# Latent attention as sixteen one-head units, with its head norm and rotation moved between the projection's slots

**Profile.** How to read it: one execution, slowest core, us unless ns; L and a number is a source line. 1 busy time by engine, 2 the same in 40 slices (tenths; PEclk the granted TensorE clock), 3 DMA queues, 4 the chain that set the end, 5 groups by cost and what they waited for, 6 DMA issues and landing times.

```text
span 2146.4 us, 38127 instructions
## 1 busy us (share of the span) xinstructions
PE 2062.6 (96%) x16492; PEld 2005.8 (93%) x16492; DVE 1428.2 (67%) x2115; ACT 1040.5 (48%) x1608; POOL 146.8 (7%) x230
## 2 busy tenths in 40 slices
PE   8999999999998999999999998679999999999999
PEld 7999999999988999999999998459999999999999
DVE  5787559886655788887787776436666555556454
ACT  5564454455644545554454455235444444555443
POOL 0005001110000011001101100200000000000000
PEclk9999999999999999999999999789999999999999
DMA  6431248874523688778868873124666444343443
GB/s 243 157 147 51 82 187 319 306 278 175 196 80 118 235 308 302 264 273 303 306 250 306 307 268 146 40 79 171 254 257 212 157 186 188 140 155 155 179 178 136
DMA packets 74388, 434.35 MB, mean 202 GB/s; under 512 B 8420, under 2 KB 8436, under 8 KB 34157
## 3 DMA queue, kind: packets, MB, share of 16 engines
q1 hardware_dynamic: 46460, 329.66, 40.3%
q0 software_dynamic: 27472, 100.69, 13.2%
q10 hardware_dynamic: 288, 1.57, 0.2%
HBM read 430.82 MB, written 1.06 MB: 201 GB/s over the span
## 4 chain that ended last, share of the span: by engine, by line
PE 88%; DVE 9%; ACT 2%; issue 1%; DMA 1%; SPq 0%; ACTq 0%; DVEq 0%
PE WRK L501 58%; PE ACC L501 28%; DVE low L1839 3%; DVE AR L1861 1%; DVE PROJ L2039 1%; DMA raw<-in_weights 1%; DVE XL L1856 0%; DVE AR L2003 0%; ACT high L1231 0%; ACT PROJ L1231 0%; DVE MRING L1916 0%; ACT AR L1396 0%; DVE X L1895 0%; DVE SIDE L2144 0%; PE ACC L718 0%
## 5 line engine op out<-in xcount | busy, mean ns | idle before, releaser
L501 PE MATMUL WRK<-XH,high 128*128 128x256 f32 x3320 | 955.4, 288 | 30.8 <-DVE XL L1856 30.1
L501 PE MATMUL WRK<-XL,high 128*128 128x256 f32 x3320 | 946.4, 285 | 0.0
L501 PE MATMUL WRK<-XH,low 128*128 128x256 f32 x3320 | 946.0, 285 | 0.0
L1839 DVE TENSOR_TENSOR low<-raw,high 128x1024 fp32r<-128x1024 f32 x618 | 729.2, 1222 | 286.7 <-ACT high L1231 286.1
L1231 ACT ACTIVATE high<-raw 128x1024 fp32r<-128x1024 f32 x618 | 618.6, 1049 | 259.6 <-DMA raw<-in_weights 154.2
L501 PEld LDWEIGHTS WRK<-XH,high 128*128 128x128 f32 x3320 | 644.5, 194 | 40.2 <-issue 32.4
L501 PEld LDWEIGHTS WRK<-XL,high 128*128 128x128 f32 x3320 | 644.8, 194 | 1.5 <-issue 1.2
L501 PEld LDWEIGHTS WRK<-XH,low 128*128 128x128 f32 x3320 | 644.4, 194 | 0.0
L501 PE MATMUL ACC<-HIDH,high 128*128 128x256 f32 x1232 | 351.0, 285 | 1.1 <-DVE HIDL L1930 1.1
L501 PE MATMUL ACC<-HIDH,low 128*128 128x256 f32 x1232 | 348.6, 283 | 0.0
L501 PE MATMUL ACC<-HIDL,high 128*128 128x256 f32 x1232 | 348.6, 283 | 0.0
(11 more groups left out here) (300 smaller groups left out, 1729.4 us busy)
## 6 DMA issues: line engine op xcount, KB each, us to landing
raw<-in_weights SPq DMA_DIRECT2D x309, 1024.0 KB, 4.9
MRING<-in_wmod POOLq DMA_DIRECT2D x184, 512.0 KB, 5.0
PROJ<-bias_line POOLq DMA_DIRECT2D x1, 1536.0 KB, 8.2
cst<-in_cst SPq DMA_DIRECT2D x1, 1502.5 KB, 17.3
SIDE<-in_mem SPq DMA_DIRECT2D x4, 256.0 KB, 3.8
X<-in_x SPq DMA_DIRECT2D x1, 1024.0 KB, 12.6
SIDE<-in_mem POOLq DMA_DIRECT2D x1, 1024.0 KB, 5.3
SIDE<-in_ctx ACTq DMA_DIRECT2D x1, 1024.0 KB, 8.1
```

Source lines behind the costliest of these rows:

```text
L501: return te.matmul(out, lhsT, rhs, start=start, stop=stop, **kw)
L1839: last = ve.tensor_tensor(m.low[:, n % RAW, cols], m.raw[:, n % RAW, cols], m.high[:, n % HIGH, cols].bitcast(F32), ALU.subtract)
```

**Old kernel.**

- median of 3 runs: 2146.54 us (2145.43 to 2147.37)
- the profiled execution: 2147.72 us, span 2146.4 us
- TensorE (PE) busy: 2062.6 us, 96% of the span
- VectorE (DVE) busy: 1428.2 us, 67%
- ScalarE (ACT) busy: 1040.5 us, 48%
- GpSimd (POOL) busy: 146.8 us, 7%
- chain that ended last: PE 88%, DVE 9%, ACT 2%, issue 1%, DMA 1%
- mean granted TensorE clock: 0.979 of full speed

**Task.**

```python
def latent_part(x, cs, ...):                       # cut from second_block
    h, hc = modulate(x, ...), modulate(cs, ...)
    kc, vc = project_ctx_kv(hc, w_in_a, qk_g)      # keys rms-normed per head
    q, k, v, p = project_a(h, w_in_a, qk_g)        # q and k rms-normed per head
    q, k = apply_axial_rope(q, tabs), apply_axial_rope(k, tabs)
    k_all, v_all = concat([kc, k]), concat([vc, v])            # 512 keys, 2 heads of 64
    sc = einsum('bqhgd,bkhd->bhgqk', q, k_all) * 64 ** -0.5
    attn = einsum('bhgqk,bkhd->bqhgd', softmax(sc), v_all)
    return x + m[:, :, 5] * (concat([attn, multiscale_pool(p, pool_w, pool_scale)]) @ w_out)
```

**Change tried.** Five things change in the latent mixer. The attention becomes 16 units of one head by 128 queries by 512 keys, one PSUM bank each, four in flight; they are issued in pairs whose two heads lie on partitions 0 to 63 and 64 to 127: their score products are issued one behind the other, and their value products alternate. The head norm and the rotation are issued between the slots of the token projection, with the norm's gain and the softmax scale folded into the rotation (the largest score is found as the least of negated scores), and the sum over a head is made by one product with a block matrix that also spreads it. The unused block of the context projection is left out, and the tokens' first two slots are no longer projected together. The pooling's product moves into the attention, and three quarters of the sums of the first two output slots are made before the last pair's values. The output weights' rows are swapped by halves in the host's layout to suit that order.

```diff
--- before.py
+++ after.py
...
+        self.key_squares, self.query_squares = m.AR[3][:, 0:1024], m.AR[3][:, 1024:2048]
+        self.key_root = m.MIX[:, 0:4, :].rearrange("p b t -> p (b t)")
+        self.query_root = m.MIX[:, 4:8, :].rearrange("p b t -> p (b t)")
+        self.turn = m.MIX[:, 8:12, :].rearrange("p b t -> p (b t)")
+
+        self.key_sums = [m.ACC[:, g, :] for g in range(2)]
+        self.query_sums = [m.WRK[:, 3, :], m.ACC[:, 0, :]]
+        self.key_turned, self.query_turned = m.ACC[:, 2, :], [m.ACC[:, 3, :], m.ACC[:, 1, :]]
+
+        self.units = [(g, 2 * pair + h, a) for g in range(2) for pair in range(2) for a in range(TT2) for h in range(2)]
...
-    def attend(units, use, scores, values):
-        base = UNITS[use][0]
-        for n in range(len(units) + 2):
-            if n >= 2:
-                te.wait_ge(s.turned_copied, base + n - 1)
-                if units[n - 2].half:
-                    values(units[n - 2])
-            if n < len(units):
-                scores(units[n]).then_inc(s.scored, 1)
-            if 1 <= n <= len(units):
-                u = units[n - 1]
-                te.wait_ge(s.shared, base + n)
-                kts = u.keys // P
-                for h in range(u.count):
-                    for kt in range(kts):
-                        at = h * kts + kt
-                        last = te.transpose(u.space[:, at // 4, (at % 4) * P:(at % 4 + 1) * P],
-                                            u.prob[:, h, kt * P:(kt + 1) * P], ident)
-                last.then_inc(s.turned, 1)
 
     def memory_scores(space, qm, a):
...
         w = Latent(m)
-        project(SLOTS["in_ac"], copied("in_ac"), "hc", {0: lambda: sum_of_squares("attn")}, release=True)
-        te.wait_ge(s.copied, COPIED["in_ac"][1])
-        project(SLOTS["in_a"], copied("in_a"), "attn", blocks=lambda u: (0, 1) if u < 5 else (0,))
-        te.wait_ge(s.copied, COPIED["in_a"][1])
-        head_norm("qk2", 2, True)
-
-        te.wait_ge(s.head_scaled, 1)
-        for b in range(4):
-            mm(m.WRK[:, b // 2, (b % 2) * S:(b % 2 + 1) * S], m.c("rope"), m.PROJ[:, b, :])
-        for g in range(2):
-            last = mm(m.WRK[:, 2, g * S:(g + 1) * S], m.c("rope"), w.KK[:, g, S:2 * S])
-        last.then_inc(s.roped, 1)
-        for kt in range(4):
-            last = te.transpose(m.WRK[:, 3, kt * P:(kt + 1) * P], w.VT[:, kt * P:(kt + 1) * P], ident)
-        last.then_inc(s.vt, 1)
-        te.wait_ge(s.vt_out, 3)
-        te.wait_ge(s.rope_done, 1)
-
-        def scores(u):
-            for h in range(4):
-                part, block = w.part(u.group, h)
-                last = mm(u.space[:, h, :], m.PROJ[part, block, u.half * P:(u.half + 1) * P], w.KK[part, u.group, :])
-            return last
-
-        def values(u):
-            g = u.group
-            for h in range(4):
-                part, _ = w.part(g, h)
-                for kt in range(4):
-                    last = mm(m.WRK[part, h // 2, 0:S], w.vtok[:, kt, g * C:(g + 1) * C], w.PTs[:, h, kt, :],
+        ac, a = COPIED["in_ac"][0], COPIED["in_a"][0]
+        project(SLOTS["in_ac"], lambda u: None, "hc", {0: lambda: sum_of_squares("attn")}, release=True,
+                blocks=lambda u: (0, 1) if u == 0 else (0,))
+
+        def key_norm():
+            te.wait_ge(s.head_squared, 1)
+            for g in range(2):
+                last = mm(w.key_sums[g], m.c("half"), w.two(w.key_squares, g))
+            last.then_inc(s.head_summed, 1)
+            te.wait_ge(s.rope_gain, 1)
+            for g in range(2):
+                last = mm(w.key_turned[:, g * S:(g + 1) * S], w.rope[1], w.KK[:, g, S:2 * S])
+            last.then_inc(s.roped, 1)
+
+        def query_norm(n):
+            def run():
+                te.wait_ge(s.head_squared, n + 2)
+                if n:
+                    te.wait_ge(s.head_rooted, 2)
+                mm(w.query_sums[n], m.c("half"), w.two(w.query_squares, n)).then_inc(s.head_summed, 1)
+                for b in range(2):
+                    last = mm(w.query_turned[n][:, b * S:(b + 1) * S], w.rope[0], m.PROJ[:, 2 * n + b, :])
+                last.then_inc(s.roped, 1)
+            return run
+
+        def turn_values():
+            te.wait_ge(s.copied, a + 4)
+            te.wait_ge(s.rope_done, 1)
+            for kt in range(4):
+                last = te.transpose(w.key_turned[:, kt * P:(kt + 1) * P], w.VT[:, kt * P:(kt + 1) * P], ident)
+            last.then_inc(s.vt, 1)
+
+        def bank_free(u):
+            return None if u == 0 else (s.copied, ac + u) if u < 3 else (s.copied, a + u - 2)
+
+        project(SLOTS["in_a"], bank_free, "attn", ring=2, together=False, blocks=lambda u: (0, 1) if u < 5 else (0,),
+                beside={1: key_norm, 2: query_norm(0), 3: query_norm(1), 4: turn_values})
+
+        base, units = UNITS["latent"][0], len(w.units)
+
+        def scores(n):
+            g, h, half = w.units[n]
+            part, block = w.part(g, h)
+            if n in (0, 8):
+                te.wait_ge(s.rope_done, 2 + n // 8)
+            mm(m.WRK[:, n % 4, :], m.PROJ[part, block, half * P:(half + 1) * P], w.KK[part, g, :]).then_inc(s.scored, 1)
+
+        def turn(n):
+            te.wait_ge(s.shared, base + n + 1)
+            for kt in range(4):
+                last = te.transpose(m.WRK[:, n % 4, kt * P:(kt + 1) * P], w.prob(m, n)[:, kt * P:(kt + 1) * P], ident)
+            last.then_inc(s.turned, 1)
+
+        def values(j):
+            te.wait_ge(s.turned_copied, base + 2 * j + 2)
+            for kt in range(4):
+                for n in (2 * j, 2 * j + 1):
+                    g, h, half = w.units[n]
+                    part, _ = w.part(g, h)
+                    at = (h // 2) * S + half * P
+                    last = mm(m.ACC[part, 2 + g, at:at + P], w.vtok[:, kt, g * C:(g + 1) * C], w.turned(m, n)[:, kt, :],
                               kt == 0, kt == 3)
-            last.then_inc(s.valued_out, 1)
-            te.wait_ge(s.latent_out, g + 1)
-
-        attend(w.units, "latent", scores, values)
-
-        te.wait_ge(s.pooled, 1)
-        for g in range(4):
-            last = mm(m.WRK[:, 2 + g // 2, (g % 2) * S:(g % 2 + 1) * S], m.s("pool_w")[:, g * P:(g + 1) * P],
-                      w.pooled[:, g, :])
-        last.then_inc(s.pool_out, 1)
+            if j in (3, 7):
+                last.then_inc(s.valued_out, 1)
+
+        def pool_weights():
+            te.wait_ge(s.pooled, 1)
+            for g in range(4):
+                last = mm(m.ACC[:, g // 2, (g % 2) * S:(g % 2 + 1) * S], m.s("pool_w")[:, g * P:(g + 1) * P],
+                          w.pooled[:, g, :])
+            last.then_inc(s.pool_out, 1)
+
+        te.wait_ge(s.copied, a + 6)
+        te.wait_ge(s.head_rooted, 4)
+        pairs = units // 2
+        for j in range(pairs + 1):
+            if j < pairs:
+                if j >= 2:
+                    te.wait_ge(s.turned_copied, base + 2 * j - 2)
+                scores(2 * j)
+                scores(2 * j + 1)
+            if j:
+                turn(2 * j - 2)
+                turn(2 * j - 1)
+            if j == 2:
+                te.wait_ge(s.vt_out, 3)
+            if j >= 2:
+                values(j - 2)
+            if j == 5:
+                te.wait_ge(s.rope_done, 3)
+                pool_weights()
+        te.wait_ge(s.heads_out, 2)
+        te.wait_ge(s.latent_out, 1)
+        open_sums(range(3))
+        add_out("out_a", 0, 8, range(6))
+        add_out("out_a", 1, 8, range(6))
+        values(pairs - 1)
+        te.wait_ge(s.mixed, 3)
...
         w = Latent(m)
-
-        def context(u):
+        slots, shift = SLOTS["in_ac"], m.shift(0, 3, "c")
+        squares(m.X, (s.added, 8 * SUMS["ffn2"]))
+        round_half()
+        root_of_sums("attn", m.RINV2)
+        round_half()
+        ac.wait_ge(s.used, slots[0] + 1)
+        copy(w.KK[:, :, 0:S], bank(0)).then_inc(s.copied, 1)
+        for k in range(DK - 1):
+            ac.wait_ge(s.x_read, 7 * len(TWO) + k + 1)
+            high_part("attn", k, shift)
+        ac.wait_ge(s.used, slots[1] + 1)
+        copy(w.VT[:, 0:S], bank(1)[:, 0, :]).then_inc(s.copied, 1)
+        high_part("attn", DK - 1, shift)
+        round_slot()
+
+        def key_squares():
+            ac.wait_ge(s.copied, COPIED["in_a"][0] + 1)
+            ac.activation(heads(w.key_squares, 2), w.KK, ACT.Square).then_inc(s.head_squared, 1)
+
+        def query_squares(n):
+            ac.wait_ge(s.copied, COPIED["in_a"][0] + n + 2)
+            ac.activation(heads(w.two(w.query_squares, n), 2), w.queries(m, n), ACT.Square).then_inc(s.head_squared, 1)
+
+        def root(sums, out):
+            ac.activation(out, sums, ACT.Ln, scale=1.0 / C, bias=m.epsc[:, 0:1]).then_inc(*own.up())
+            ac.wait_ge(*own.now())
+            ac.activation(out, out, ACT.Exp, scale=-0.5).then_inc(s.head_rooted, 1)
+
+        for u, n in enumerate(SLOTS["in_a"]):
+            round_slot()
+            if u == 1:
```

(243 more changed lines are left out.)

84 lines of the change are left out of this document (34 added, 50 removed).

**Forecast.** The prediction took the 86.8 us chain passing between engines, from last copied slot to output projection, as the bound; 86.8 - (6.5 + 30 + 4) = 46.3 us saved, 2146.5 - 46.3 = 2100 us, range 2091 to 2113.

**Outcome.** Change in run time: -1.7%.

The changed kernel takes 2111.65 us (median of 4 runs, 2107.04 to 2115.29) where the kernel before takes 2146.95 us (2145.43 to 2148.43): 35.3 us less, a ratio of 0.9834 with a 95% interval of 0.9812 to 0.9857. The profiled execution took 2109.58 us, with a span of 2108.3 us.

What follows compares the result with a forecast made beforehand.

Steps and rivals of the forecast that it cites:

- The term of the attention: Attention: sixteen units at 1.85 us with hand-overs, 30 us, plus 2 us to fill and 2 us for the pooling's product.
- The prediction's slower case: Attention at low clock without overlapping hand-overs: 5.3 us a unit, 85 us; norm stalling projection slots; 2155 us, chance 0.01.
- The term of head norm and rotation: Behind the projection, 24.2 us: issued between its slots with a third fewer columns, 6.5 us stays on TensorE's path.
- The step that failed: Output projection: its sums cover the last values' wait, and its 20.4 us piece otherwise stays.
- no gain ahead of the projection: Before the tokens' projection: leaving out the context block gives nothing, since VectorE's norm chain sets the start.

**Why the prediction was right in direction and range, and 12 us too low.**

**The main cause.** The kernel became 35.3 us faster (2146.95 to 2111.65 us). In the profiled executions the attention saved 20.1 us (62.5 to 42.4), the projection with head norm and rotation 17.4 us (57.7 to 40.3), the stage ahead of it 4.3 us, and the output projection lost 9.2 us. The attention became faster because one pair of units' TensorE work now overlaps the next pair's exponentials and copies. With only that overlap taken away again, and every operation kept, the kernel took 2147.6 us. That this is the time of before is chance: the gain ahead of the attention stayed, and the attention took 73.5 us, 11.0 more than before, and the output projection 36.3, 11.3 more. So sixteen small units without the overlap are slower than the four large ones, whose next scores were already issued ahead of the last turning. What the overlap is worth in the changed kernel comes from two sources. With TensorE kept busy by idle products the pair-by-pair kernel took 2128.85 us: of the attention's 32 us, up to about 17.5 us are the dependent chain itself, and about 14 us are TensorE's clock, which stands at its lower level, 1.2 GHz (granted clock 0.50), for whole pairs where they are finished one after the other, at 0.61 on average. Against the kernel before the clock gave little: its attention ran at 0.78 on average, the changed kernel's at 0.82. The Trainium skill, page "TensorE: Matmul & The Clock Gate", section "Loop structure matters more than you think", says that the loop nest decides whether the matmuls stay warm. By that rule, the trace agrees: the same products took about 1.1 us a piece in the overlapped order and 2 us in the serial one.

**The term of the attention: right mechanism, 8.4 us short.** The prediction put the stretch, pooling and filling included, at 34 us, with the busiest engine's pace of 1.6 us a unit and hand-overs to 1.85. It took 42.4 us. The busiest engine's pace was right: of a pair's 4.36 us TensorE works 3.2, 1.6 a unit. But it waits for the other 1.18 us, so the pace is 2.18 us a unit, which over sixteen units is 5.3 us more than 1.85. From the first least score to the last turning's end, 37.8 us, TensorE was busy 28.1, VectorE 24.4 and ScalarE 20.4. The pace is a loop of waits instead. The next pair's scores wait for the copies of the turned pair before, and ScalarE takes each copy behind an exponential that in turn waits for VectorE's least score: 1.18 + 0.68 + 0.78 + 0.49 + 0.67 + 0.50 us, and 0.06 us between them. Four banks were counted as four units in flight; by the order of instructions the loop goes once around per pair. This is read from the chain of waits; no run changed the order of the loop. The start costs more still: the first scores are begun at 1346.9 us, but their least score starts at 1350.5, behind the last slot's low part and the second half of the queries' rotation on VectorE, and the first two pairs run at a granted clock of 0.62 to 0.75. The prediction's slower case, in which no hand-over overlaps, put the attention at 85 us; finished pair by pair it took 73.5.

**The term of head norm and rotation: right in size (17.4 us saved for 17.7 predicted), mostly for the other reason.** The prediction said that the work becomes cheap because it moves into the slack beside the projection's slots, and because its columns shrink by a third. With norm and rotation, in their new form, put back behind the last slot, the time from the projection's first product to the first scores was only 2.4 us longer (42.7 us instead of 40.3), and the kernel took 2118.91 us. Behind the last slot the work took 10.6 us in its new form and 24.3 us in its old one. So most of the gain comes from the rest of what the change does there: the sum over a head and its spreading in one product, gain and scale folded in ahead of time, and keys and queries in three pieces that follow each other through the engines. How these divide was not tried.

**The step that failed: that the output projection otherwise stays.** It grew from 25.0 to 34.2 us, the largest miss of the sum. The early sums use three quarters of the first two output slots before the last pair's values, and the last quarter after them. Both slots are therefore given back almost together, at 1402.4 and 1403.9 us, where before they came back 5.8 us apart. The next feed-forward's slots are asked for then, and 2 MB of modulation vectors, which wait for the same last values, at 1400.8 us. The two slots land 9.0 and 10.9 us after their requests, where before they took 4.9 and 4.8; the DMA engines move 358 GB/s in the stretch in which TensorE worked 8.6 of 13.2 us. With the first two slots used whole behind the last values, the three requests spread over 12.3 us, each slot landed within 4.8 us, and the stretch from the last turning to the last addition took 28.5 us instead of 35.2; the kernel took 2104.88 us. With the modulation loads alone delayed, that stretch took 30.4 us, but the kernel only came to 2110.07. So the requests' coming together is the cause, and most of it is the collision with the modulation vectors. The second slot, which is the one that TensorE's path waits for, was asked for no later than with whole slots, counted from the last turning (15.5 us against 15.3). The chain passes through ScalarE, which rounds the late slot ahead of the squares that TensorE waits for in the last output slot.

**The step that missed the other way: no gain ahead of the projection.** The prediction held that VectorE's norm chain sets the start of the tokens' projection, so nothing could come from there. The chain does set it, but the change reorders it: 1.4 us of waiting for ScalarE's rounding and a whole slot's low part (2.36 us) no longer stand between the root and the norm, and half a slot less (1.1 us) behind it. That stage shrank from 16.0 to 11.7 us.

**The luck in it.** The attention and the output projection missed by 8.4 and 9.2 us in the same direction, and what brought the median inside the range, 2091 to 2113 us, is that a stage counted as nothing gave 4.3 us. Without them it would have stood at about 2116 us, an estimate from the trace; two of the four runs lie above 2113 us as it is.

**What moved for no reason of the change.** Behind the mixer the span is 4.4 us shorter. Three later stages that start after a pause run their first products in 11.74 us instead of 13.14 and 13.23, and in 32.50 instead of 33.99. The same code shows either duration from kernel to kernel, the pair-by-pair one 13.22 and the one with busy TensorE 11.74, so this is no gain of the change, and it is why single medians here can't be read to better than a few microseconds.

**The turns.** Two heads' value products in turns, each for half of the array's columns, take 1.09 us a pair; one head after the other, 1.58. The Trainium skill, page "TensorEngine Tiling (Array Packing)", section "When to Use Tiling", counts a stationary side of 64 columns as twofold column tiling. By that rule the products overlap, and the trace agrees in kind, with 1.45 times the speed; no run separates the overlap from the fact that in turns no two neighbouring products add to the same sums. It isn't what made the kernel faster: in a row the pair's period stayed at 4.36 us, since TensorE waits there anyway, and the attention stretch grew by 1.0 us.

**What to carry to other kernels.**

Where small dependent pieces pass between engines, write down the loop of waits and not only the busiest engine: the pace is the time once around that loop, and the order in which an engine takes its copies and its functions is part of it. Overlap can be worth more than its own chain where TensorE would otherwise idle: here the mean granted clock of the pair-by-pair attention was 0.61, and 1.00 once its idle time was filled. And before sums are begun early to hide a small wait, ask what they hold and which transfers will then start together: here hiding 1 us of copy brought 4 MB of requests within 3.1 us and cost 6.7 us.

**What the runs showed of the hardware.**

The serial order of pairs cost 32 us in the attention, of which the clock was about 14, although TensorE was busy for only 28.1 us of the overlapped attention. Products of zeros that nothing reads held the granted clock at 1.00 for the whole 56.5 us. And a 1 MB slot landed 4.7 to 4.9 us after its request when alone, 7.6 us after it when another slot had been asked for 1.4 us ahead, 9.0 us after it with 2 MB of other loads asked for from 1.6 us ahead, and 10.9 us after it with both.
